# First products of the next pair or head ahead of its first logits, and output products in halves

**Profile.** How to read it: one execution, slowest core, us unless ns; L and a number is a source line. 1 busy time by engine, 2 the same in 40 slices (tenths; PEclk the granted TensorE clock), 3 DMA queues, 4 the chain that set the end, 5 groups by cost and what they waited for, 6 DMA issues and landing times.

```text
span 2233.3 us, 25027 instructions
## 1 busy us (share of the span) xinstructions
PE 2204.4 (99%) x10154; PEld 1772.9 (79%) x10154; DVE 1061.1 (48%) x1658; ACT 762.1 (34%) x978; POOL 1009.5 (45%) x323
## 2 busy tenths in 40 slices
PE   8999999999999999999999999999999999999998
PEld 7768888888777778888888888888886767888887
DVE  6535035456377451445557431435558525035455
ACT  2553233332344332333322232323323662233331
POOL 4124445554333343554555643545635334445453
PEclk9999999999999999999999999999999999999999
DMA  4223333332221232333323322333415213333332
GB/s 180 76 76 126 115 113 136 105 114 102 94 76 76 76 113 76 132 132 119 112 109 117 115 105 84 132 132 113 137 62 173 83 41 128 118 113 132 114 114 74
DMA packets 38434, 242.70 MB, mean 109 GB/s; under 512 B 4264, under 2 KB 5416, under 8 KB 11824
## 3 DMA queue, kind: packets, MB, share of 16 engines
q1 hardware_dynamic: 35712, 236.21, 29.8%
q10 hardware_dynamic: 2608, 4.88, 0.8%
HBM read 238.41 MB, written 2.67 MB: 108 GB/s over the span
## 4 chain that ended last, share of the span: by engine, by line
PE 95%; DVE 3%; ACT 2%; issue 0%; POOL 0%; DMA 0%; SPq 0%; DVEq 0%; ACTq 0%
PE bank L1184 18%; PE bank L1186 17%; PE bank L1185 17%; PE bank L1474 5%; PE bank L1475 5%; PE bank L1476 5%; PE bank L1234 4%; PE bank L1236 4%; PE bank L1235 4%; PE bank L1373 2%; PE bank L1378 2%; PE bank L1374 2%; PE bank L1273 1%; PE bank L1717 1%; PE bank L1688 1%; PE bank L1295 1%
## 5 line engine op out<-in xcount | busy, mean ns | idle before, releaser
L992 POOL TENSOR_TENSOR wlo<-raw,whi 128x2048 fp32r<-128x2048 f32 (+4 forms) x152 | 713.7, 4700 | 566.1 <-ACT whi L579 566.1
L1184 PE MATMUL bank<-XH,whi 128*128 128x512 f32 x1717 | 676.5, 394 | 1.7 <-DVE dK L1951 0.9
L1186 PE MATMUL bank<-XH,wlo 128*128 128x512 f32 x1717 | 669.0, 390 | 0.0
L1185 PE MATMUL bank<-XL,whi 128*128 128x512 f32 x1717 | 668.3, 389 | 0.0
L1184 PEld LDWEIGHTS bank<-XH,whi 128*128 128x128 f32 x1717 | 322.3, 188 | 84.6 <-issue 17.0
L579 ACT CAST whi<-raw 128x2048 fp32r<-128x2048 f32 (+4 forms) x152 | 288.7, 1901 | 293.8 <-PE bank L1184 164.3
L1186 PEld LDWEIGHTS bank<-XH,wlo 128*128 128x128 f32 x1717 | 322.2, 188 | 68.0
L1185 PEld LDWEIGHTS bank<-XL,whi 128*128 128x128 f32 x1717 | 322.5, 188 | 64.3
L1029 POOL TENSOR_TENSOR AL<-AS,AH 128x1024 fp32r<-128x1024 f32 x40 | 123.6, 3091 | 345.0 <-ACT AH L628 345.0
L2103 DVE TENSOR_TENSOR HF<-sil,bank 128x512 f32<-128x512 f32 x56 | 38.5, 688 | 458.2 <-PE bank L1186 458.2
L1474 PE MATMUL bank<-whi,AH 128*128 128x512 f32 x448 | 174.3, 389 | 0.0
(11 more groups left out here) (298 smaller groups left out, 2879.2 us busy)
## 6 DMA issues: line engine op xcount, KB each, us to landing
raw<-w_ffn_gu SPq DMA_DIRECT2D x88, 1024.0 KB, 4.9
raw<-w_ffn_st SPq DMA_DIRECT2D x56, 1024.0 KB, 4.9
GB<-gb SPq DMA_DIRECT2D x8, 1024.0 KB, 7.0
raw<-w_ffn_dn SPq DMA_DIRECT2D x8, 1024.0 KB, 5.1
raw<-w_diff_in SPq DMA_DIRECT2D x6, 1280.0 KB, 5.7
raw<-w_ev_in SPq DMA_DIRECT2D x6, 1024.0 KB, 4.9
raw<-w_od_in SPq DMA_DIRECT2D x4, 1536.0 KB, 7.1
raw<-w_mla_pair SPq DMA_DIRECT2D x4, 1088.0 KB, 5.6
```

The lines of the kernel that those rows point to most:

```text
L992: pool.tensor_tensor(wlo[:, off:off + size], raw[:, off:off + size], whi[:, off:off + size].bitcast(F32), ALU.subtract).then_inc(lo_ready, 1)
L1184: release(pe.matmul(out, whi[:, off:off + P], xh, start=start, stop=False))
L1185: pe.matmul(out, whi[:, off:off + P], xl, start=False, stop=False)
L1186: return pe.matmul(out, wlo[:, off:off + P], xh, start=False, stop=stop)
```

**Starting point.**

| what | value |
|---|---|
| profiled execution, its time / its span | 2235.09 us / 2233.3 us |
| PE busy (matmul) | 2204.4 us, 99% |
| DVE / ACT / POOL (GpSimd) busy | 1061.1 / 762.1 / 1009.5 us |
| PE idle until the lambda product's input (DVE) | 0.8 us, once |
| PE idle before the last transposes: latent / differential / forget mixer (ACT copy) | 0.8 / 0.7 / 1.2 us |
| matmuls of channel 4's output product, first and last start | 1824.58 / 1827.21 us |
| starts of 128x512 matmuls, apart, right after 1814.95 us / from 1817.41 us | 0.43 / 0.23 us |
| granted PE clock, 1797 to 1814 / 1814 to 1848 us / whole span | 0.90 / 0.95 / 1.00 |

**Reference program.**

```python
def forgetting_attention(q, k, v, log_f):          # then concatenated with the convolution branch, @ w_out
    logits = einsum(q_block, k[:q1]) * scale + cum[q] - cum[k]      # causal, blocks of 128 queries
    out = softmax(logits) @ v[:q1]

def _diff_mixer(x, w_in, ..., w_o, lambda_init):
    lam = exp(sum(lam_q1 * lam_k1)) - exp(sum(lam_q2 * lam_k2)) + lambda_init
    a = softmax(logits_map0) - lam * softmax(logits_map1)
    return (rmsnorm(a @ v) * (1 - lambda_init)) @ w_o
```

**Modification.** In the forget-gate mixer the first slot of the next pair's products is issued before each pair's first logits instead of after them, and the beginning of the last pair gets the output products of channel tile 0 and half of tile 1 around its value transposes. DVE copies the last key tile before the reciprocals of step 11. In the differential mixer the first slot of each head's products goes before that head's first logits. In all three attention mixers the last output product is split in two halves of two token tiles, one on each side of a group of transposes. The small matmul for lambda, and the ACT exponential of it, go behind the first tile of the latent mixer's second unit.

```diff
@@ -676,14 +676,14 @@
 
             unit.add()
 
-            act.wait_ge(small_pe, 1)
-            act.activation(lam[:, 4:6], bank[4][:, 0:2], ACT.Exp).then_inc(small_act, 1)
-            small.add()
             split_w()
             for j, b, t in LATENT_TILES:
                 act.wait_ge(tile_done, t)
                 act.activation(CH[:, j, :], bank[b][:], ACT.Copy, scale=pcol("g_c", j)).then_inc(act_hi, 1)
                 act.activation(squares[:, j, :], bank[b][:], ACT.Square).then_inc(squared, 1)
+            act.wait_ge(small_pe, 1)
+            act.activation(lam[:, 4:6], bank[4][:, 0:2], ACT.Exp).then_inc(small_act, 1)
+            small.add()
             tiles.add(6)
 
             def exp_rows(A, i, m, qb, col):
@@ -1250,10 +1250,10 @@
                             claim(b0 + t)
                         token_product(b0 + t, t, off + (k - first) * HALF, xh, xl, k == 0, k == depth - 1)
 
-            def out_k(off, place, xh, xl, ready, begin=False, end=False):
+            def out_k(off, place, xh, xl, ready, begin=False, end=False, rows=range(NB)):
 
                 pe.wait_ge(*ready)
-                for t in range(NB):
+                for t in rows:
                     if begin:
                         claim(t)
                     token_product(t, t, off + place * HALF, xh, xl, begin, end)
@@ -1551,13 +1551,13 @@
             unit.add()
 
             pe.wait_ge(mem_ready, len(COUNTS))
-            pe.wait_ge(small_dve, 1)
-            pe.matmul(bank[4][:, 0:2], ones[:], lam[:, 0:2], start=True, stop=True).then_inc(small_pe, 1)
             off = begin_unit()
             for t in range(3):
                 tile((3, 0, 1)[t], [off + (k * 3 + t) * P for k in range(KD)])
                 if t == 0:
                     mean_squares(5, 3, KVR, 1)
+                    pe.wait_ge(small_dve, 1)
+                    pe.matmul(bank[4][:, 0:2], ones[:], lam[:, 0:2], start=True, stop=True).then_inc(small_pe, 1)
                 if t == 1:
                     spread_root(7)
 
@@ -1604,9 +1604,9 @@
                     value_end(attend(6 + m, slice(0, P), mV[p % 2][m], slice(0, P), mPT[m]), 6 + m)
                     out_ready[2 * p + m] = (va_free, vas.n)
 
-            def mla_out(k):
-
-                out_k(off, k % 4, *attended(k), out_ready[k], k == 0, k == KD - 1)
+            def mla_out(k, rows=range(NB)):
+
+                out_k(off, k % 4, *attended(k), out_ready[k], k == 0, k == KD - 1, rows)
 
             for s in range(16):
                 p, qb = divmod(s, 4)
@@ -1632,14 +1632,18 @@
                 if p < 3:
                     if qb or p == 0:
                         mla_steps(off, MLA_SLOTS[2 * qb])
+                elif qb < 3:
+                    mla_out((0, 2, 4)[qb])
                 else:
-                    mla_out((0, 2, 4, 5)[qb])
+                    mla_out(5, (0, 1))
                 for m in range(2) if s else ():
                     p_transposes(6 + m, mL[(s - 1) % 2][m], (s - 1) % 4 + 1)
                 if p < 3:
                     mla_steps(off, MLA_SLOTS[2 * qb + 1])
                 elif qb < 2:
                     mla_out((1, 3)[qb])
+                elif qb == 3:
+                    mla_out(5, (2, 3))
             for m in range(2):
                 p_transposes(6 + m, mL[1][m], NB)
             mla_attend(3)
@@ -1692,9 +1696,9 @@
 
                 return YH[:, k, :], YL[:, k, :]
 
-            def diff_out(k):
-
-                out_k(off, k % 4, *headed(k), out_ready[k], k == 0, k == KD - 1)
+            def diff_out(k, rows=range(NB)):
+
+                out_k(off, k % 4, *headed(k), out_ready[k], k == 0, k == KD - 1, rows)
 
             unit_tiles(2, 0)
             for s in range(32):
@@ -1703,8 +1707,8 @@
                 if j == 0:
                     kept = tiles.at(-1 if h in (2, 4, 6) else 0)
                     off = begin_unit()
-                    if h == 0:
-                        head_steps(off, 0, 0)
+                    if h < 7:
+                        head_steps(off, h, 0)
                     pe.wait_ge(tile_free, kept)
                 if s == 30:
                     off = begin_unit()
@@ -1719,10 +1723,12 @@
                 if h and j == 1:
                     diff_attend(h - 1)
                 if h < 7:
-                    if s:
+                    if j:
                         head_steps(off, h, 2 * j)
+                elif j < 3:
+                    diff_out((0, 2, 4)[j])
                 else:
-                    diff_out((0, 2, 4, 5)[j])
+                    diff_out(5, (0, 1))
                 if j == 0 and h in LATE_V:
                     v_transposes(7, dVT, dvt_ready)
                 if h and j == 3:
@@ -1733,6 +1739,8 @@
                     head_steps(off, h, 2 * j + 1)
                 elif j < 2:
                     diff_out((1, 3)[j])
+                elif j == 3:
+                    diff_out(5, (2, 3))
             freed[5] = (p_ready, probs.at(1))
 
             def last_part(t, i):
@@ -1867,37 +1875,44 @@
 
                 return (fYH[:, k, :], fYL[:, k, :]) if k < 2 else attended(k)
 
-            def odd_out(k):
+            def odd_out(k, rows=range(NB)):
 
                 place = (ODD_SETS[0] + ODD_SETS[1]).index(k) % 4
-                out_k(off, place, *mixed_odd(k), out_ready[k], k == 0, k == 3)
+                out_k(off, place, *mixed_odd(k), out_ready[k], k == 0, k == 3, rows)
 
             for s in range(16):
                 p, qb = divmod(s, 4)
                 i, n = p % 2, (qb + 1) * P
-                if s == 0:
+                if qb == 0:
                     off = begin_unit()
-                    pair_steps(off, ODD_SLOTS[0])
-                if qb == 0:
-                    pe.wait_ge(tile_free, tiles.at())
-                if qb == 0 and p:
-                    off = begin_unit()
+                    kept = tiles.at()
+                    if p < 3:
+                        pair_steps(off, ODD_SLOTS[0])
+                    pe.wait_ge(tile_free, kept)
                 claim(4)
                 claim(5)
                 for m in range(2):
                     half = slice(64 * m, 64 * m + 64)
                     logit_end(pe.matmul(bank[4 + m][:, 0:n], fQ[i][half, qb * P:n], fK[i][half, 0:n], start=True, stop=True), 4 + m)
+                if s == 12:
+                    odd_out(0)
                 if qb == 0:
                     v_transposes(6, fVT, tiles.at())
+                if s == 12:
+                    odd_out(1, (0, 1))
                 if qb == 1 and p:
                     odd_attend(p - 1)
                 if p < 3:
-                    if s:
+                    if qb:
                         pair_steps(off, ODD_SLOTS[2 * qb])
                     if qb == 3:
                         pair_steps(off, ODD_SLOTS[7])
+                elif qb == 1:
+                    odd_out(1, (2, 3))
+                elif qb == 2:
+                    odd_out(5)
                 elif qb:
-                    odd_out((1, 5, 7)[qb - 1])
+                    odd_out(7, (0, 1))
                 if s in (3, 4):
                     rows_of((1, 3)[s - 3])
                 if s in (7, 8):
@@ -1908,8 +1923,10 @@
                     pair_steps(off, ODD_SLOTS[2 * qb + 1])
                 if s == 14:
                     off = begin_unit()
-                if p == 3 and qb < 3:
-                    odd_out((0, 4, 6)[qb])
+                if p == 3 and qb in (1, 2):
+                    odd_out((4, 6)[qb - 1])
+                if s == 15:
+                    odd_out(7, (2, 3))
                 if s in (2, 3):
                     rows_of((0, 2)[s - 2])
                 if s in (7, 8):
@@ -2482,7 +2499,7 @@
                     forget_logits(s, m, qb, c + m, 4 + m)
                 if qb == 0 and p < 4:
                     take_value(lambda: dve.tensor_copy(fV[p % 2][:].rearrange("p k d -> p (k d)"), bank[6][:]))
-                if s < 16:
+                if s < 16 and s != 11:
                     inverse_sums(c)
                 if qb == 1 and p in (1, 2):
                     ohs.add()
@@ -2492,6 +2509,8 @@
                     low_value(2 if s == 13 else 3, 6)
                 for t in finished(ODD_SLOTS[2 * qb] + ODD_SLOTS[2 * qb + 1], (KD,) * 3) if p < 3 else ():
                     copy_tile((fVT, fQ[o], fK[o])[t][:], t)
+                if s == 11:
+                    inverse_sums(c)
                 taps(min(5, len(taps_left)))
                 if s == 3:
                     row_stats(0)
```

**After the run.** New time over old: 1.0014, so close to no change.

The kernel takes 2237.49 us (median of 20 runs, 2235.28 to 2238.85); the kernel before took 2234.31 us (20 runs, 2232.48 to 2236.32). The ratio is 1.0014, 95% interval 1.0008 to 1.002: 0.14% slower, about 3.2 us. The profiled execution took 2236.09 us, its span is 2234.3 us; it is one of the shortest of the 20.

A forecast was written before the change was run, and what follows sets the result against it. TensorE was taken to bound the kernel, busy 2204.4 of 2233.3 us, so a reordering wins back only waits. The terms 1.2 + 0.3 - 0.5 gave about 1 us saved, 2233.0 us, range 2229.5 to 2235.5.

The forecast's parts named there:

- TensorE is busy for 159.93 of 160 us in heads 1 to 6, so there is nothing to remove: Differential mixer heads 1 to 6, and second and third forget pair: moving steps ahead of logits has nothing to remove.
- the new waits: New small waits for the V copy may cost 0.5 us, subtracted in the sum.
- At the start of the last pair 5 us are lost now, and 1.5 us of them are won: Last forget pair's start: waits, slowed transposes and six slowed products counted as 5 us; some 1.5 remain as saving.
- GpSimd's low part: Last forget pair: channel 4's products need it behind GpSimd's weight cast; TensorE would arrive about 1819 and wait 3.5 to 4 us.
- The clock may fall again: Last forget pair's start: the saving of some 1.5 us would be less if TensorE's clock falls again.
- The ends of the mixers stay, lambda brings 0.3 us: Mixers' ends keep 0.7 to 1.2 us despite halved output products; the moved lambda product saves perhaps 0.3 of its 0.8 us.

**Why the prediction was wrong.**

The forecast was 2233.0 us, about 1 us faster, in a range of 2229.5 to 2235.5 us. Measured were 2237.49 us against 2234.31 us, and in a later session 2238.03 us against 2234.45 us.

**The main cause: putting products ahead of a head's or pair's first logits took them away from behind those logits, where they had been hiding the logits' consumers.** Each of the two moves loses about 1.2 us, and the four profiles that have it (with ScalarE's casts in their old places) show the loss at the same places. Measured by how much later the same instruction starts than in the profile before, the logits of the differential mixer drift from 0.53 to 1.73 us late with the whole change, and from 0.52 to 1.74 us with this move alone. In the second and third forget pair, 1.40 to 2.62 us with the whole change, and 1.17 to 2.41 us with that move alone. Both moves alone took 2237.03 us against 2235.47 us, the change without them 2235.64 us.

The prediction's steps, one by one:

- *TensorE is busy for 159.93 of 160 us in heads 1 to 6, so there is nothing to remove.* True, and the wrong question: a stretch without waits has nothing to win and everything to lose. The prediction gave the new waits 0.5 us; they cost 2.4 us. This step failed. It counted who would wait for the V copy, but not that the first logits also start a chain: exponentials, then ScalarE's weight cast, then GpSimd's part of it (6.8 us), then a DVE instruction that GpSimd holds up, then the minima that free the next logits' bank. In head 5 that chain ran 1.4 us later, of which 0.4 reached TensorE. With ScalarE's cast put behind the head's second step that DVE instruction took 0.18 us instead of 3.8 us and the loss there was gone, though the cast cost 11 us elsewhere. The rest of the 1.2 us is 0.2 us for the V copy in each of three heads, 0.3 us at the start of head 6, and smaller shifts either way that were not separated. In the forget pairs the V copy waits for the minima of the first logits, and TensorE waits 0.44 us for the copy, of the 0.62 us lost in each pair.
- *At the start of the last pair 5 us are lost now, and 1.5 us of them are won.* The waits came as forecast: 1.35, 0.74 and 0.87 us became 0.18 us, and 3.26 us came back behind the value product, against a forecast of 3.5 to 4 us for GpSimd's low part. Of these, 2.29 us are put down to bank 6, which the next transposes need and which DVE cannot read until ScalarE, behind its weight cast, has made the high part; but GpSimd's low part was ready only at 1825.51 us, just before TensorE went on at 1825.57 us, so it set the end. What failed was the size of what could be won. The three waits make 2.96 us; the rest of the 5 us was a fall of the clock, which the reorder does not remove and which was deeper there than in most executions: from step 11 to step 14 of the forget-gate mixer the old order took 25.38 us there, 22.81 to 25.50 us in six profiles, 24.36 on average. The new order took 25.13 us on average of four. Between the profile of the kernel before and the first one of the whole change, the stretch did shrink by 1.64 us, near the forecast 1.5 us, but that was luck of the clock: six of its output matmuls were slowed before, none after. Where none was slowed, the old order took 22.81 us (the kernel with the two moves alone) and the new one 23.74 us (the whole change). So this part, which was to bring 1.2 us, loses perhaps 0.8 us; with four and six executions that is no firm number.
- *The clock may fall again.* It did, in three of four profiles of the new order: 8, 8 and 12 matmuls were slowed, starting 0.43 us apart instead of 0.23, against 0 to 7 in the old. The granted clock of 1807 to 1830 us was 0.85 to 1.00 in both orders. Ahead of each fall TensorE had idled, 3.0 us in three pieces (old) or 3.0 to 3.3 us in two (new); with the same waits one profile of each order kept its full clock. The Trainium skill ("TensorE: Matmul & The Clock Gate", Part 1) knows two levels, 1.2 and 2.4 GHz, and says of a kernel's start that the same kernel meets the slow one for a different number of matmuls from run to run. The profiles here show the like in the middle of a kernel: 0 and 8 slowed matmuls in two profiles of the whole change.
- *The ends of the mixers stay, lambda brings 0.3 us.* At the ends of the latent and the forget-gate mixer they stay, 0.8 and 1.2 us. At the end of the differential mixer the halved last product won 0.3 us in every profile that has it. The lambda product shows nothing above the spread of 0.6 us at the start: its wait of 0.76 us is gone, and a wait of 0.41 to 0.86 us for the weights behind it stands in its place.

The sum by the profiles: 1.2 + 1.25 for the two moves, 0.3 off for the halves, 0.8 for the last pair, about 2.9 us slower, where the forecast was 1 us faster. Of these 4 us, 1.95 lie in the cost of the two moves (0.5 us forecast) and 2.0 in the last pair (1.2 us to be won). The timed runs say 3.2 and 3.6 us for the whole. The profile of the whole change shows only 1.0 us more span than the one before, since the one after met no slow matmuls and the one before met six. What stays open: the parts timed alone do not add up to the whole (1.6 + 0.2 us), but each of these ratios is uncertain by about 0.0009, 2 us, and the interval of the two moves, 1.0 to 1.0017, reaches down to no loss. The split rests on the profiles.

**What to carry to other kernels.**

A group of products ahead of a dependent step hides what that step waits for, but it is taken from behind the step, where it hid what waits for the step; list both before moving it, and the consumers of the consumers, down to the engine that casts the next weights. In a stretch where the bottleneck engine has no idle time, a reorder has nothing to win, so price what it can lose. When a gain includes a dip of the granted clock, read it in several executions before it is put into a sum.

**What the runs showed of the hardware.**

A DVE instruction with 128x8 elements and both inputs in SBUF took 3.79 and 3.80 us while GpSimd subtracted 128x3072 elements, ended 0.02 and 0.03 us behind it, and took 0.18 us when GpSimd was idle. In heads 1 to 4 of the kernel before, beside subtractions of 128x2560, the same instruction took 2.7 us and ended about 0.03 us behind GpSimd each time. The Trainium skill ("SBUF — State Buffer", Who interferes with whom) says that a VectorE instruction with two inputs in SBUF contends with a GpSimd instruction that reads SBUF, and that whichever issues first has the shared port for its whole instruction while the other is blocked; these rows agree. In this kernel, where GpSimd subtracts weights for 4.5 to 6.8 us at a time, a small DVE step of that kind cost up to 3.8 us, and how much it costs depends on when the subtraction starts.
